# Where 68 weight casts and all instruction orders stand in a two-layer recurrent decoder step

**Trace summary.** The page is one execution under the profiler, slowest core; times in us unless marked ns, Lnnn a source line. Parts: engine busy times, 40 slices in busy tenths (PEclk is TensorE's granted clock), DMA queues, the critical chain, the costliest instruction groups (busy, mean ns, idle before and its releaser), DMA issues.

```text
span 2599.9 us, 51201 instructions; the slowest of 8 cores (2570.8 to 2600.1 us)
## 1 busy us (share of the span) xinstructions
PE 2321.9 (89%) x14844; PEld 1233.3 (47%) x14844; DVE 1814.8 (70%) x3323; ACT 1602.7 (62%) x2913; POOL 807.2 (31%) x1010
## 2 busy tenths in 40 slices
...
GB/s 163 184 144 179 137 192 188 199 214 180 174 240 169 212 196 228 243 243 270 190 153 244 250 140 138 140 144 163 143 152 136 191 140 128 162 280 287 303 274 236
DMA packets 123421, 503.78 MB, mean 194 GB/s; under 512 B 13824, under 2 KB 14352, under 8 KB 113936
## 3 DMA queue, kind: packets, MB, share of 16 engines
...
HBM read 505.24 MB, written 111.35 MB: 237 GB/s over the span
## 4 chain that ended last, share of the span: by engine, by line
PE 53%; DVE 16%; DMA 13%; issue 9%; ACT 5%; POOL 3%; DVEq 1%; SPq 0%; ACTq 0%; POOLq 0%
PE bank L1199 53%; DMA wf_s<-wbf 6%; DVE xc L1970 4%; DVE h L1970 2%; DMA wm_s<-wbf 1%; DMA hbx_s<-hin 1%; DVE xc L1967 1%; ACT L1544 1%; DMA gh_s<-Sng 1%; DVE h L1962 1%; DMA hbx_s<-hsp 1%; DVE Sx L1970 1%; DMA wm_s<-wts 1%; DMA Sng<-st_gh 1%; DVEq L715 1%
## 5 line engine op out<-in xcount | busy, mean ns | idle before, releaser
L1199 PE MATMUL bank<-hbx_s,wm_s 128*128 128x512 bf16 (+1 forms) x3040 | 625.7, 355 | 38.3 <-DMA wm_s<-wts 24.7
L1199 PE MATMUL bank<-hbm_s,wf_s 128*128 128x512 bf16 (+1 forms) x2560 | 519.8, 357 | 41.7 <-DMA wf_s<-wbf 18.6
L1199 PE MATMUL bank<-hid_s,wf_s 128*128 128x512 bf16 (+1 forms) x2560 | 502.8, 352 | 17.9 <-DMA wf_s<-wbf 11.4
L1199 PEld LDWEIGHTS bank<-hbx_s,wm_s 128*128 128x128 bf16 x3040 | 280.0, 100 | 315.3 <-issue 62.0
L1544 ACT ACT_TABLE_LOAD x266 | 341.3, 1283 | 68.8 <-PE bank L1199 33.3
L1199 PEld LDWEIGHTS bank<-hbm_s,wf_s 128*128 128x128 bf16 x2560 | 235.7, 101 | 277.7 <-issue 65.7
L1199 PEld LDWEIGHTS bank<-hid_s,wf_s 128*128 128x128 bf16 x2560 | 232.3, 99 | 257.0 <-issue 35.6
L1199 PE MATMUL bank<-yT_s,wm_s 128*128 128x512 bf16 (+1 forms) x1280 | 253.5, 358 | 29.4 <-POOL yT_s L2383 23.8
L1546 ACT ACTIVATE rl<-bank 128x512 f32<-128x512 f32 (+1 forms) x320 | 165.8, 533 | 180.9 <-PE bank L1199 168.9
L1962 DVE TENSOR_TENSOR hid_s<-bank,rl 128x512 bf16<-128x512 f32 (+1 forms) x256 | 147.4, 591 | 143.0 <-ACT rl L1546 139.8
L1970 DVE SCALAR_TENSOR_TENSOR xc<-u,pcol_s,xc 128x512 f32<-128x512 f32 (+2 forms) x288 | 190.5, 661 | 31.6 <-DVE xc L1970 1.4
...
## 6 DMA issues: line engine op xcount, KB each, us to landing
wf_s<-wbf SPq DMA_DIRECT2D x288, 512.0 KB, 6.2
wm_s<-wbf SPq DMA_DIRECT2D x284, 512.0 KB, 6.2
wbf<-wts POOLq DMA_DIRECT2D x68, 512.0 KB, 16.2
wf_s<-wts POOLq DMA_DIRECT2D x32, 512.0 KB, 11.8
wbf<-wf_s SPq DMA_DIRECT2D x32, 512.0 KB, 11.5
wm_s<-wts POOLq DMA_DIRECT2D x26, 512.0 KB, 10.3
wbf<-wm_s SPq DMA_DIRECT2D x26, 512.0 KB, 9.2
h<-hin SPq DMA_DIRECT2D x4, 2048.0 KB, 12.3
```

Of the source, the lines that this page charges most:

```text
L1199: return e.matmul(out, lhsT=lhsT, rhs=rhs, start=start, stop=stop)
```

**Timings so far.**

- time, median of 3 runs (range): 2607.87 us (2605.39 to 2615.45)
- span of the profiled execution, slowest core: 2599.9 us (cores: 2570.8 to 2600.1)
- granted TensorE clock, mean of a die: 0.957 and 0.957
- busy: PE, DVE, ACT, POOL: 2321.9, 1814.8, 1602.7, 807.2 us
- DMA moved: 503.78 MB, mean 194 GB/s
- casts `wbf<-wts`: 68, issued at 286.7 to 1005.9 us, median 16.2 us to landing
- chain that ended last: PE 53%, DVE 16%, DMA 13%, issue 9%, ACT 5%, POOL 3%

**Task.**

```python
for layer in range(2):
    mixed = _even_mixer(h, ...) if layer % 2 == 0 else _odd_mixer(h, ...)
    #  even: u = h @ w_in_even; causal conv; chunked SSD scan | RG-LRU scan;  concat @ w_out_even
    #  odd:  u = h @ w_in_odd;  chunked GLA (4 heads) | HGRN2 (8 heads);      concat @ w_out_odd
    h = _layer_norm(ALPHA * h + mixed, ln1_g, ln1_b)
    h = _layer_norm(ALPHA * h + square(relu(h @ w1)) @ w2, ln2_g, ln2_b)
```

**Patch.** Only the texts `ORDER` and `BANKS` differ. Each engine has the same words, in another order; no instruction, size, ring depth or wait rule is changed. The casts stand elsewhere in GpSimd's list, counted by the pass whose mixer steps surround them:

| pass | 1 | 2 | 3 | 4 | 5 and after its mixer |
|---|---|---|---|---|---|
| casts before | 8 | 30 | 30 | 0 | 0 |
| casts after | 10 | 17 | 20 | 12 | 9 |

The orders of all five engines and the bank of every tile are also new. Cut to its core (one stretch of GpSimd's list each, and the first lines of TensorE's list and of the banks):

```diff
 ORDER = {
     "pe": """
-cv.0 cv.1 cv.2 cv.3 dt.0 cv.4 s1.0.g0 z.0 dt2.0.t s2.0.e dt2.0.e cv.5 s1.0.g1 s2.1.e cb.0 s2.2.e bt.0 s1.1.g1 s1.1.g0 s1.0.x z.1 s2.0.u s3.0.y s1.1.x
+dt.0 cv.0 cv.1 cv.2 cv.3 cv.4 z.0 s2.0.e dt2.0.t dt2.0.e s1.0.g0 s1.0.g1 cb.0 bt.0 cv.5 s1.1.g0 cb.1 s2.1.e z.1 cv.6 bt.1 s1.2.g0 s1.0.x s1.1.g1
...
     "pool": """
...
-wc.12 wc.13 s3.0.a wc.14 s3.1.a cv.7.t1 wc.15 s3.2.a wc.16 cv.8.t1 wc.17 cv.8.h cv.9.h cv.9.t1 wc.18 wc.19 s3.0.z s3.1.z s3.3.a wc.20 cv.10.h wc.21
-cv.10.t1 s3.2.z s3.3.z wc.22 wc.23 s3.4.a wc.24 s3.5.a cv.11.h cv.11.t1 cv.12.h wc.25 wc.26 wc.27 wc.28 s3.4.z s3.5.z wc.29 s3.6.a cv.12.t1 cv.13.t1
...
-lsm.3 lsm.5 wc.38 lsm.7 wc.39 cv.1.h cv.1.t1 cv.2.h wc.40 wc.41 wc.42 wc.43 wc.44 wc.45 ts.0.b wc.46 cv.2.t1 cv.3.t1 cv.3.h cv.4.t1 cv.4.h cv.5.t1
...
+s3.0.a df.31 cv.8.h cv.8.t1 lsf.5 cv.9.t1 s3.1.a s3.0.z cv.9.h lsf.7 wc.16 wc.17 wc.18 s3.2.a cv.10.h s3.1.z s3.3.a cv.10.t1 wc.19 s3.2.z wc.20 s3.3.z
+cv.11.h cv.11.t1 s3.4.a cv.12.h s3.4.z wc.21 s3.5.a cv.12.t1 cv.13.h s3.5.z wc.22 wc.23 cv.13.t1 s3.6.a cv.14.t1 s3.6.z cv.14.h cv.15.t1 rg1.0.x0
...
+sx.0 cv.0 cv.1.h ts.0.b wc.47 sx.1 lsm.1 lsm.3 wc.48 cv.1.t1 cv.2.t1 cv.2.h lsm.5 cv.3.h cv.3.t1 lsm.7 cv.4.t1 bm.0 cv.4.h sx.2 cv.5.t1 wc.49 cv.5.h
...
+lsm.7 c1.0.b c1.0.e wc.59 c1.1.e c1.1.b wc.60 c1.2.b c1.2.e wc.61 c1.3.e c1.3.b c0a.4 c1.4.b c1.4.e c0a.5 wc.62 c1.5.e c1.5.b c0a.6 c1.6.b c1.6.e
+wc.63 c0a.7 c1.7.b c1.7.e wc.64 c0a.8 c1.8.e c1.8.b c0a.9 c1.9.b c1.9.e wc.65 c0a.10 c1.10.b c1.10.e c0a.11 lsf.1 c1.11.e c1.11.b hx.0 lsf.3 wc.66
...
 BANKS = """
-0123456701 2435434160 4752061720 5476163402 7534072145 3016126307 5260701457 0472064124 6153624607 2041625746 0357412504 1534153714 0736251407 3651402613
+0123456701 2345701234 5671203451 7050617326 0541276501 7203741604 5173206732 0214520520 1657234527 4561340513 2736124215 6731504675 1402367514
...
```

More of the change, by code:

```diff
@@ new lines @@
+s1.7.g1 s1.7.g0 p2.0 s3.5.i s3.5.y z.6 s1.6.x z.7 p2.1 s2.6.u s3.6.y s2.7.e p2.2 s1.7.x cv.13 rg1.0.g0 s3.6.i rg1.0.g1 s2.7.u s3.7.y rg1.1.g0 cv.14
+s3.7.i cv.15 cv.16 rg1.0.r0 rg1.0.i0 p2.3 p2.4 rg1.0.r1 rg1.0.i1 cv.17 p2.5 rg1.1.r0 gn.1 rg1.1.i0 cv.18 rg1.1.i1 rg1.1.r1 p2.6 rg1.1.g1 cv.19
+rg1.2.g0 rg1.2.r0 rg1.2.r1 rg1.2.i1 rg1.2.i0 p1.16 p1.17 p2.7 rg1.3.g0 rg1.3.r0 rg1.3.i0 rg1.2.g1 rg1.3.g1 p1.18 p1.19 rg1.3.r1 p1.20 rg1.3.i1 p1.21
+p1.22 p1.23 p1.24 p1.25 dt.0 op.0 op.1 p1.26 s2.0.e p1.27 lsm.0 op.2 lsm.1.s op.3 p1.28 p1.29 op.4 lsm.2 lsm.1.x lsm.3.x lsm.3.s op.5 s2.1.e p1.30
@@ new lines @@
+s1.0.g1 dt2.0.t op.6 lsm.4 p1.31 lsm.5.s s1.0.g0 dt2.0.e op.7 cv.0 cv.1 p2.8 p2.9 cv.2 cv.3 bt.0 p2.10 lsm.5.x lsm.7.x lsm.6 lsm.7.s s1.1.g1 p2.11
+cv.4 cb.0 s1.1.g0 bt.1 lsf.1.x lsf.0 p2.12 cv.5 lsf.1.s lsf.2 s1.2.g0 s1.0.x s1.2.g1 cb.1 lsf.3.s s2.0.u s3.0.y lsf.3.x s3.0.i cv.6 p2.13 s1.1.x
+s2.2.e cv.7 p2.14 s2.1.u s3.1.y lsf.5.x s1.3.g0 s1.2.x lsf.4 cv.8 s3.1.i z.0 p2.15 s2.2.u s1.3.g1 p1.0 p1.1 lsf.7.x s1.3.x s3.2.y s3.2.i p1.2 p1.3
+lsf.5.s s2.3.e lsf.6 s2.3.u s1.4.g1 lsf.7.s z.1 p1.4 p1.5 s3.3.i s3.3.y cv.9 p1.6 p1.7 s1.4.x z.2 s2.4.e p1.8 p1.9 p1.10 p1.11 s2.4.u s1.4.g0 z.3
@@ new lines @@
+rg1.3.g0 rg1.3.r0 rg1.3.i0 rg1.3.i1 rg1.3.r1 rg1.3.g1 p2.12 p2.13 p2.14 lsf.0 lsf.1.s lsf.1.x p2.15 lsf.2 lsf.3.s lsf.3.x lsf.5.x dt.0 lsf.4 lsf.5.s
+op.0 op.1 lsf.7.x lsf.6 op.2 lsf.7.s op.3 lsm.0 lsm.1.s lsm.1.x op.4 op.5 op.6 s2.0.e lsm.2 s2.1.e lsm.3.s lsm.3.x lsm.5.x op.7 lsm.4 lsm.5.s cv.0
+s1.0.g0 cv.1 lsm.6 lsm.7.x cv.2 dt2.0.t cv.3 dt2.0.e lsm.7.s z.0 cv.4 cv.5 s1.0.g1 cv.6 bt.0 s1.1.g0 cv.7 s1.1.g1 s1.2.g0 bt.1 p1.0 p1.1 p1.2 p1.3
+cb.0 p1.4 p1.5 p1.6 cb.1 s1.0.x p1.7 s2.0.u s3.0.y s1.2.g1 cv.8 s2.2.e s3.0.i s1.1.x p1.8 s2.3.e p1.9 s2.1.u s3.1.y s1.3.g1 p1.10 z.1 p1.11 s3.1.i
@@ new lines @@
+s1.3.g0 p1.12 s1.2.x p1.13 p1.14 p1.15 z.2 s3.2.y s2.2.u cv.9 s1.3.x z.3 s2.4.e s3.2.i p2.0 s2.3.u z.4 s1.4.g0 s1.4.g1 s1.5.g0 p2.1 s3.3.i z.5 s3.3.y
+s1.4.x p2.2 cv.10 s1.5.g1 s1.6.g0 p2.3 s2.5.e s3.4.y s2.4.u cv.11 gn.0 s1.5.x z.6 s3.4.i p2.4 s1.6.g1 s2.6.e s1.7.g0 s2.5.u s3.5.y p2.5 p2.6 s3.5.i
+s1.6.x rg1.0.g0 s1.7.g1 s2.6.u cv.12 z.7 cv.13 s3.6.y rg1.0.g1 s1.7.x s3.6.i p2.7 s2.7.u rg1.1.g0 p1.16 p1.17 s2.7.e s3.7.y s3.7.i cv.14 rg1.0.r0
+rg1.1.g1 p1.18 p1.19 gn.1 cv.15 rg1.0.i0 rg1.0.i1 rg1.0.r1 p1.20 p1.21 cv.16 rg1.1.r0 cv.17 rg1.1.i0 p1.22 rg1.1.r1 rg1.1.i1 p1.23 p1.24 p1.25
@@ new lines @@
+rg1.2.g1 cv.18 cv.19 p1.26 p1.27 p1.28 p1.29 p1.30 p1.31 rg1.3.g1 rg1.2.g0 rg1.2.i1 rg1.2.r1 rg1.2.i0 rg1.2.r0 rg1.3.g0 rg1.3.r0 rg1.3.i0 rg1.3.r1
+p2.8 p2.9 p2.10 p2.11 lsf.0 lsf.1.s p2.12 lsf.1.x rg1.3.i1 p2.13 p2.14 lsf.2 p2.15 dt.0 lsf.3.s lsf.4 lsf.3.x lsf.5.x lsf.5.s lsf.6 op.0 lsf.7.x
+lsf.7.s op.1 op.2 op.3 op.4 op.5 s2.0.e lsm.0 s2.1.e op.6 cv.0 cv.1 op.7 lsm.1.x lsm.1.s lsm.3.x dt2.0.t sv.0.e lsm.2 dt2.0.e cv.2 s1.0.g0 lsm.5.x
+lsm.3.s s1.0.g1 lsm.4 cv.3 bt.0 lsm.5.s sv.1.e lsm.6 s1.1.g1 s1.1.g0 lsm.7.x lsm.7.s s2.2.e sv.2.e bt.1 cv.4 cb.0 s3.0.i cv.5 z.0 cb.1 z.1 cv.6 cv.7
@@ new lines @@
+s1.2.g1 s1.0.x z.2 s2.3.e s1.1.x s2.0.u sv.0.a s2.1.u sv.0.b s3.0.y sv.0.c sv.0.d sv.1.a sv.1.b s3.1.i s1.2.g0 sv.1.c s1.3.g1 sv.1.d s3.1.y s3.2.i
+p1.0 p1.1 p1.2 s1.2.x z.3 p1.3 s1.3.g0 s2.4.e cv.8 s2.2.u sv.3.e sv.2.a p1.4 s1.3.x s3.2.y sv.2.b s2.3.u sv.2.c s3.3.i p1.5 sv.2.d cv.9 s1.4.g0 s3.3.y
+s1.4.g1 p1.6 p1.7 s1.5.g0 s1.5.g1 s2.5.e s1.4.x gn.0 cv.10 p1.8 p1.9 p1.10 s2.4.u s2.6.e p1.11 s3.4.y s1.5.x s3.4.i s1.6.g1 sv.4.e sv.3.a sv.3.b
+sv.3.c sv.3.d s1.6.g0 s2.5.u s2.7.e s3.5.y p1.12 p1.13 z.4 cv.11 s3.5.i sv.5.e sv.4.a sv.4.b sv.4.c sv.4.d cv.12 p1.14 p1.15 s3.6.i s1.7.g1 p2.0
@@ new lines @@
+s1.6.x rg1.0.g0 s2.6.u s1.7.g0 sv.6.e sv.5.a sv.5.b sv.5.c p2.1 p2.2 z.5 s3.6.y z.6 s1.7.x p2.3 sv.5.d p2.4 s3.7.i p2.5 rg1.0.g1 p2.6 sv.7.e sv.6.a
+s2.7.u z.7 s3.7.y p2.7 sv.6.b sv.6.c cv.13 sv.6.d gn.1 rg1.0.i0 rg1.1.g0 rg1.0.r0 p1.16 p1.17 p1.18 p1.19 p1.20 sv.7.a p1.21 sv.7.b sv.7.c rg1.0.i1
+rg1.0.r1 cv.14 cv.15 p1.22 p1.23 cv.16 cv.17 rg1.1.g1 rg1.1.i0 rg1.1.r0 cv.18 rg1.2.g1 sv.7.d p1.24 p1.25 rg1.1.r1 rg1.1.i1 p1.26 p1.27 cv.19 p1.28
+p1.29 p1.30 p1.31 rg1.3.g1 rg1.2.g0 p2.8 rg1.2.r0 rg1.2.i0 rg1.2.r1 rg1.2.i1 rg1.3.g0 rg1.3.i0 rg1.3.r0 rg1.3.r1 rg1.3.i1 lsf.0 p2.9 p2.10 p2.11
@@ new lines @@
+c2.9.s c2.9.k p1.23 p1.24 c0b.9.g0 c0a.10.q p1.25 c3.9 c0b.10.v0 c0a.11.k c4.8 p1.26 p1.27 c0b.10.g0 p1.28 p1.29 c2.10.k c5.8 p1.30 p1.31 c0a.11.q
+c4.9 p2.8 c2.10.s p2.9 c3.10 c5.9 p2.10 c0b.11.g0 p2.11 c0b.11.v0 c2.11.k c4.10 lsf.0 lsf.1.x lsf.1.s p2.12 c5.10 lsf.2 lsf.3.x c2.11.s c3.11 p2.13
+p2.14 c4.11 lsf.3.s lsf.4 c5.11 p2.15 lsf.5.s lsf.5.x lsf.6 lsf.7.s lsf.7.x op.0 lr.0 op.1 c0a.0.gk c0a.1.gk op.2 op.3 op.4 lsm.0 c0a.2.gk lsm.1.x
+op.5 op.6 c0a.0.q lsm.3.x c0a.0.k lsm.1.s op.7 lsm.2 lsm.3.s c0a.3.gk c0b.0.v1 lsm.4 lsm.5.s lsm.5.x c2.0.s c0b.0.v0 lsm.7.x lsm.6 c0a.1.k c0a.1.q
@@ new lines @@
+c0a.0.gk lsf.4 c5.11 c0a.1.gk p2.15 lsf.5.s lsf.6 op.0 op.1 lsf.7.x lsf.7.s op.2 op.3 lsm.0 lsm.1.x lsm.1.s op.4 op.5 op.6 c0a.2.gk op.7 c0a.0.k
+lsm.3.x lsm.5.x lsm.2 lsm.3.s c0b.0.v1 lsm.4 lsm.7.x c0a.0.q c0a.3.gk c0a.1.q lsm.5.s lsm.6 c0a.1.k lsm.7.s c0b.0.g0 c0b.0.v0 c2.0.k c0b.0.g1 c2.0.s
+c0b.1.v0 c0b.1.v1 c2.1.s c3.0.u0 c3.0.u c2.1.k c0a.2.q c0b.1.g0 c0a.2.k c0b.2.v1 c0b.1.g1 c3.1.u0 c3.1.u c4.0.o0 c4.0.o c0b.2.v0 c0a.3.q c2.2.s
+c0b.2.g0 c5.0 c0b.3.v1 c0a.3.k c0b.2.g1 c4.1.o0 c4.1.o c2.2.k c0b.3.g1 c5.1 p1.0 c3.2.u0 c3.2.u p1.1 c0b.3.v0 c0b.3.g0 p1.2 c2.3.s p1.3 c2.3.k p1.4
@@ new lines @@
+p1.5 p1.6 p1.7 p1.8 c0a.4.q p1.9 p1.10 p1.11 c0a.4.k p1.12 p1.13 p1.14 p1.15 c0a.5.k p2.0 p2.1 c2.4.k p2.2 c0b.4.v0 c3.3.u0 c3.3.u c0a.5.q p2.3
+c4.2.o0 c4.2.o p2.4 c2.4.s c0a.6.k c5.2 p2.5 c2.5.k c0b.5.v0 p2.6 c4.3.o0 c4.3.o c3.4 p1.16 c2.5.s c5.3 p1.17 p1.18 p1.19 p1.20 p2.7 p1.21 c0a.6.q
+c0b.4.g0 p1.22 p1.23 p1.24 p1.25 c0b.5.g0 c2.6.k p1.26 c0a.7.k c0b.6.v0 c3.5 c0a.7.q p1.27 c4.4 c0b.7.v0 c3.6 c2.6.s c5.4 p1.28 c0a.8.k c4.5 p1.29
+p1.30 c5.5 p1.31 c2.7.k c0b.6.g0 c0a.8.q c2.7.s c3.7 c0b.7.g0 p2.8 c0a.9.k p2.9 c2.8.k c0a.9.q c4.6 c0b.8.v0 c0a.10.k c5.6 c2.8.s p2.10 c0b.8.g0
@@ new lines @@
+c0a.1.k c0b.0.g0 c0b.0.g1 c0a.2.k p1.0 p1.1 c4.0.o0 c4.0.o c0b.2.v1 p1.2 c5.0 p1.3 p1.4 c2.1.s p1.5 p1.6 p1.7 c0a.3.q c2.1.k p1.8 p1.9 p1.10 p1.11
+p1.12 c2.2.s c3.1.u0 p1.13 c0b.1.g0 p1.14 c0b.1.g1 c3.1.u p1.15 c2.2.k c0b.2.v0 c4.1.o0 c4.1.o c0a.3.k c5.1 c3.2.u0 c3.2.u p2.0 c0b.2.g0 c0b.2.g1
+c4.2.o0 c4.2.o c0b.3.v1 c5.2 c0a.4.k c2.3.s c0b.3.g0 c2.3.k c0b.3.v0 c0b.3.g1 c3.3.u0 c3.3.u c0a.5.k c0a.4.q c0b.4.g0 c0b.4.v0 c0b.5.v0 c4.3.o0 c4.3.o
+c0a.5.q c5.3 c2.4.k p2.1 c2.4.s c3.4 p2.2 c0a.6.q c0a.6.k c0b.6.v0 p2.3 c2.5.k c0a.7.q c3.5 c4.4 c2.5.s c0a.7.k c0b.5.g0 c5.4 c0b.6.g0 c0b.7.v0
@@ new lines @@
+op.0 op.1 op.2 op.3 c0a.0.gk lsm.1.x op.4 c0a.1.gk c0a.2.gk op.5 op.6 c0a.0.q c0a.0.k op.7 lsm.3.x c0b.0.v0 c2.0.k lsm.0 lsm.1.s lsm.5.x c0b.0.g0
+lsm.7.x c3.0.u c0b.0.g1 c2.0.s c0a.3.gk lsm.2 lsm.3.s su.0.a su.0.b lsm.4 su.0.c su.0.d lsm.5.s lsm.6 lsm.7.s c0a.1.k su.1.a c0a.1.q su.1.b su.1.c
```

(46 more changed lines are left out.)

653 lines of the change are left out of this document (279 added, 374 removed), and 27 rows, old and new, of the table BANKS.

**Effect.** About level: a run takes 0.31% more time than it did.

The kernel went from 2607.93 to 2617.98 us (medians of 20 runs each). In some executions the cores of one die show a lower granted clock and take some per cent longer; the ratio of the others is 1.0031, 95% interval 1.0018 to 1.0044. It is slower by about 8 us, less than half a per cent.

What follows compares the result with a forecast made beforehand. The prediction took TensorE to set the time. From 2608 us it took 16 for transfer waits, added 4 for later weight waits and took 4 for the new orders: 2592 us, range 2566 to 2624.

Steps and rivals of the forecast that it cites:

- Casts leave the front, and about 16 us of waits go with them: In the cast stretch, 280 to 1010 us, TensorE waits 23.9 us for transfers; about 16 of those should go.
- The later stretch waits some 4 us more for weight pieces: Behind the cast stretch, TensorE's 6.6 us of waits for weight pieces should grow by some 4 us.
- the idle share of the DMA engines: About 45 us of cast DMA time go into the fifth pass, 33 into the sixth; idle DMA time holds them.
- The new orders are worth 4 us of gain, in waits that have nothing to do with DMA: Chains through vector engines and bank claims, 41 us of idle in the cast stretch: 4 us gain, wide spread.
- The strongest other way: Fresh chain waits of 12 to 16 us in the fifth pass, half the gain: about 2622 us; slower by over 0.5%: 0.26.

**Why the prediction was wrong.**

The prediction was 2592 us and faster. The kernel came out 0.31% slower (ratio 1.0031, 1.0018 to 1.0044; 2618 us), inside the stated range of 2566 to 2624 but on the other side. The main cause is the new order of the engines' steps in the fifth and sixth pass: it leaves TensorE waiting on chains through VectorE and ScalarE. From the end of the fourth pass's mixer to that of the sixth's the kernel before takes 419.9 us and the changed one 472.0. It still takes 469.4 us with every cast put back in front of that stretch. So the 27.7 us that the changed kernel had won by the end of the fourth pass's mixer were lost there, and more.

The two halves of the change do not add. Moving the casts alone gave a ratio of 1.0215, changing the orders alone 1.0305, and both together 1.0031. TensorE's waits for transfers and for tiles of other engines show how (us, mean of six cores with all records):

| | second to fourth pass: transfers | other engines | to the end of the sixth's mixer: transfers | other engines |
|---|---|---|---|---|
| before | 22.5 | 47.4 | 9.4 | 29.0 |
| only the casts moved | 23.4 | 44.7 | 51.5 | 26.8 |
| only the orders changed | 58.4 | 44.3 | 0.0 | 70.7 |
| both | 8.0 | 32.3 | 1.0 | 71.4 |

The old order loses time to transfers in the later stretch when casts stand there. The new order does not wait for transfers there, and loses as much to chains, with casts or without. In four kernels the first half was that of the changed one, and the orders behind it and the bytes of the late casts (20 of the 21 that the change moves into the fifth and sixth pass) were varied. The stretch from the end of the fourth pass's mixer to that of the sixth's took, and the whole kernel took against the kernel before:

| orders behind the third pass | late casts with full bytes | with a sixteenth |
|---|---|---|
| of before | 459.7 us, 1.0002 | 423.0 us, 0.9874 |
| of after | 472.0 us, 1.0031 | 470.3 us, 0.9989 |

Point by point:

- **Casts leave the front, and about 16 us of waits go with them.** The waits for transfers fell by 14.5 us (22.5 to 8.0), close to that, but not for the reason given. With only the casts moved they did not fall, although in the fourth pass the DMA share went from 0.96 to 0.67 and a weight piece landed in 5.1 instead of 11.2 us: that pass took 267.8 us against 265.6, and the front ended 13.6 us later. With only the orders changed the front ended 50.8 us later, waiting for weights. The lead needs both, the new order and the quicker loads. It came to 27.7 us because waits for other engines fell too.
- **The later stretch waits some 4 us more for weight pieces.** The changed kernel waits less for transfers there (9.4 to 1.0 us). What the late casts can cost shows with the old later orders behind the changed first half: waits for MLP weights of 26.1 us in the fifth pass against 2.4 before; with a sixteenth of the casts' bytes 4.8 us, and the kernel 1.3% faster than before. The prediction asked whether the idle share of the DMA engines (24%) could hold the casts' bytes, and it could: the share rose from 0.82 to 0.88 in the fifth pass. But a share says nothing of when each load must land, and the old order left little room. The Trainium skill, "DMA: Bandwidth & Descriptors", section "Issuing engines are not separate DMA queues", says that transfers started by GpSimd, ScalarE or SyncE end on the same 16 engines and interleave. By that rule casts that GpSimd starts share the engines with SyncE's loads, and the traces agree: in that pass a `wf_s` load landed in 9.8 us with full casts and in 7.1 with small ones.
- **The new orders are worth 4 us of gain, in waits that have nothing to do with DMA.** This is the step that failed, in sign and size. In the fifth and sixth pass these waits rose by 42.4 us (29.0 to 71.4). The new orders cost 47 to 50 us there even without full casts beside them: 469.1 us behind the first half of before, 469.4 with the casts put back, 470.3 with small casts, against 419.9 and 423.0 for the old orders. In the seventh to ninth pass they give 18.1 us back (TensorE's idle time 17.2 to 5.6 us); in the rest they lose 8.7.
- **The strongest other way**, fresh chain waits in the narrow fifth pass at a lower clock, named what happened there: idle time 27.5 to 53.5 us, the granted clock 0.905 to 0.837. It put the further delay on state loads; in the changed kernel the waits were for `CT`, `S`, `xdte` and `u`, tiles that VectorE and ScalarE write. It was sized at 12 to 16 us instead of 42. That its sum of 2622 us lies near the measured 2618 is luck: the front's lead and what the later passes gave back were larger than planned as well.

What stays open: the new order was replaced as a whole, five lists and the banks together, so which of its steps cost the 47 us (470.3 against 423.0) was not tried. One wait of 8.35 us was read from the timeline, where two small matmuls stand ahead of 24 others; that moving them back would win it was only argued. Nor was it tried which steps of the sixth pass's own orders cost its share.
